# A streaming encoder layer: first loads as fp32 through hardware queues with a cast on chip, and a new place for value projections and the last norm

## What was changed

The first weight block (K of head 0) and the first chunk of tokens come as fp32 into two regions that are not yet in use, RA and MT, through the queues of SyncE and ScalarE; VectorE casts the weights, ScalarE the tokens. GpSimd's transfers (all other weights, the second chunk) now start behind a memset that reads the second of those four weight pieces. The identity, the vectors and the second rotary table are asked for in another order. In the last block of tokens a tile's final norm stands right behind its own sums. In the retention tiles the six V units of the next head are spread otherwise over the tiles: the first one moves from the first tile to the third. Before a new block of tokens, the second half of the down projection is mixed with the Q and K units alone, and the six V units run after it.

```diff
--- before.py
+++ after.py
@@ -945,7 +945,9 @@
                      reads=[f"P{b}", hh.c(t, *cols)], writes=[hh.c(t, *cols)])
                 rel(b)
                 ln_stats(t, nh)
-                if nh == 1:
+                if nh == 1 and s == NST - 1:
+                    fin(s, t)
+                elif nh == 1:
                     if t > 0:
                         fin(s, t - 1)
                     if t == NT - 1:
@@ -957,39 +959,37 @@
 
         mh = STAT.ap(0, 256, F32)
         mhalf = UCAR.ap(128, 1, F32)
-        xc = xTc[0]
-
-        def head_piece(key, i):
-            wi = BLK[key]
-            sl = wslot[0, key]
-            S.dma("pool", f"hw{i}", [(WR.ap(sl * 4096 + 1024 * i, 512, BF16), w_d[wi, :, 512 * i:512 * i + 512])],
-                  writes=[WR.cells(sl * 4096 + 1024 * i, 1024)])
-
-        def x_piece(i):
-            n = CHUNKS[0][0][1]
-            S.dma("pool", f"hx{i}", [(XT.ap(4 * n * i, 2 * n, BF16), xT_d[:, 2 * n * i:2 * n * i + 2 * n])], writes=[xc[0].c((2 * i, 2 * i + 2))])
+        x0 = xTc[0][0]
+        n0 = CHUNKS[0][0][1]
         key0 = W_ORDER[0][1]
         sl0 = wfree.pop(0)
         wnext[0] = 1
         wslot[0, key0] = sl0
         wleft[0, key0] = USES[key0]
+        wst = V3(RA, 0, 4, 512, F32)
+        xst = V3(MT, 0, 4, 2 * n0, F32)
         for i in range(4):
-            head_piece(key0, i)
-            x_piece(i)
-        S.dma("sp", "id", [(scr(0, 0, 128), ident_d[:, :])], writes=[scr.c(0)])
+            S.dma("sp", f"hx{i}", [(xst(i), xT_d[:, 2 * n0 * i:2 * n0 * i + 2 * n0])], writes=[xst.c(i)])
+            S.dma("act", f"hw{i}", [(wst(i), w_d[BLK[key0], :, 512 * i:512 * i + 512])], writes=[wst.c(i)])
         load_cs(0, 0)
+        for i in range(4):
+            o = sl0 * 4096 + 1024 * i
+            S.op("dve", lambda: nc.vector.tensor_copy(out=WR.ap(o, 512, BF16), in_=wst(i)), reads=[wst.c(i)], writes=[WR.cells(o, 1024)])
+            S.op("act", lambda: nc.scalar.activation(out=XT.ap(4 * n0 * i, 2 * n0, BF16), in_=xst(i), func=AF.Copy),
+                 reads=[xst.c(i)], writes=[x0.c((2 * i, 2 * i + 2))])
         o0 = wfree[:]
         del wfree[1:]
+        S.op("pool", lambda: nc.gpsimd.memset(mhalf, -0.5), reads=[wst.c(1)], writes=["mhalf"])
         load_weights()
         load_xT(0, (1,))
         wfree.extend(o0[1:])
         load_weights()
-        load_cs(0, 1, xc[0].c((6, 8)))
+        S.dma("sp", "id", [(scr(0, 0, 128), ident_d[:, :])], writes=[scr.c(0)])
         S.dma("sp", "vec", [(vec.full.rearrange("p a b -> p (a b)"), vec_d[:, :])], writes=[vec.c()])
+        load_cs(0, 1, wc_(0, ("Q", 0)))
         S.dma("sp", "mask", [(maskt.full.rearrange("p a b -> p (a b)"), mask_d[:, :])], writes=[maskt.c()])
         S.dma("sp", "wc", [(wcs.full.rearrange("p a b -> p (a b)"), wc_d[:, :])], writes=[wcs.c()])
         S.dma("sp", "halo", [(haloT.full.rearrange("p a b -> p (a b)"), halo_d[:, :])], writes=[haloT.c()])
-        S.op("dve", lambda: nc.vector.memset(mhalf, -0.5), writes=["mhalf"])
         S.op("dve", lambda: nc.vector.tensor_copy(out=idb(0), in_=scr(0, 0, 128)), reads=[scr.c(0)], writes=[idb.c()])
 
         def run(units):
@@ -1020,7 +1020,7 @@
             for h in range(H):
                 if h + 1 < H:
                     qk, v = units_QK(s, h + 1), units_V(s, h + 1)
-                    fill = [qk[0:2] + v[0:1], qk[2:4], v[1:3], qk[4:6] + v[3:4], qk[6:8], v[4:6]]
+                    fill = [qk[0:2], qk[2:4], qk[4:6] + v[0:1], v[1:3], qk[6:8] + v[3:4], v[4:6]]
                 else:
                     fill = [conv[3 * t:3 * t + 3] for t in range(NT)]
                 for t in range(NT):
@@ -1088,8 +1088,9 @@
             run([unit_down(s, t, 0) for t in range(NT)])
             last = [unit_down(s, t, 1) for t in range(NT)]
             if s + 1 < NST:
-                mix(last, units_QK(s + 1, 0) + units_V(s + 1, 0))
+                mix(last, units_QK(s + 1, 0))
                 release()
+                run(units_V(s + 1, 0))
             else:
                 run(last)
         release()
```

## The computation

```python
def hybrid_layer(x, pos, S0, buf0, chunk_len, w_in, ...):
    proj = x @ w_in                                      # (B, L, 11264)
    q, k, v, g, cb, cc, cx, gr, gc = jnp.split(proj, SPLIT_IDX, axis=-1)
    q = rotary(q.reshape(B, L, H_RET, DK_HEAD), pos)     # 4 heads, key 256, value 512
    k = rotary(k.reshape(B, L, H_RET, DK_HEAD), pos) * (DK_HEAD ** -0.5)
    o, S = retention(q, k, v, S0, chunk_len)             # carried state S, chunks of 64
    o = o * lax.rsqrt(jnp.mean(o * o, axis=-1, keepdims=True) + RMS_EPS)
    r = (jax.nn.silu(g) * o) @ w_ret_out
    u = cc * cx
    conv = ...                                           # causal, depthwise, width 3, on u
    c = (cb * conv) @ w_conv_out
    m = jax.nn.sigmoid(gr) * r + jax.nn.sigmoid(gc) * c
    h = layer_norm(DEEPNORM_ALPHA * x + m @ w_o, ln1_g, ln1_b)
    a, b = jnp.split(h @ w_up, 2, axis=-1)               # d_ff = 2816
    y = layer_norm(DEEPNORM_ALPHA * h + (jax.nn.silu(a) * b) @ w_down, ln2_g, ln2_b)
    return y, S, padded[:, L:]
# 8 prompts of 2048 tokens (S0 = 0) and 32 running streams of 64 tokens, d_model = 1024
```

## Baseline

| what | value |
|---|---|
| time, median of 3 runs | 1631.1 us (1629.7 to 1631.76) |
| the profiled execution: its own time | 1628.35 us |
| the profiled execution: span of its slowest core (of 1614.4 to 1627.3) | 1627.3 us |
| mean granted TensorE clock of that core, share of full | 0.993 |
| TensorE (PE) busy | 1582.0 us, 97% |
| VectorE (DVE) busy | 798.1 us, 49% |
| ScalarE (ACT) busy | 465.2 us, 29% |
| GpSimd (POOL) busy | 267.5 us, 16% |
| transfers of the software queue (cast to bf16) | 151.01 MB, 55.3% of the time of 16 DMA engines |
| transfers of the hardware queue | 47.09 MB, 8.6% of the same |
| PE's share of the chain that ended last | 89% (DMA 5%, DVE 3%, issue 2%) |

### Its profile

The page is one execution under the profiler, slowest core; times in us unless marked ns, Lnnn a source line. Parts: engine busy times, 40 slices in busy tenths (PEclk is TensorE's granted clock), DMA queues, the critical chain, the costliest instruction groups (busy, mean ns, idle before and its releaser), DMA issues.

```text
span 1627.3 us, 27368 instructions; the slowest of 8 cores (1614.4 to 1627.3 us)
## 1 busy us (share of the span) xinstructions
PE 1582.0 (97%) x9288; PEld 875.3 (54%) x9288; DVE 798.1 (49%) x1466; ACT 465.2 (29%) x919; POOL 267.5 (16%) x511
## 2 busy tenths in 40 slices
PE   5899999999999989999999999999999999999997
PEld 2455566655664445555665566444555566556653
DVE  2466673246222756668524622274666852372226
ACT  0455521113110045552111311004555311131100
POOL 2122211012110222221101210022212101121102
PEclk9999999999999999999999999999999999999999
DMA  9755774559853697586465985368855766477521
GB/s 160 130 82 88 170 120 82 93 109 189 146 100 55 129 174 165 103 202 118 84 109 93 185 151 103 53 129 167 196 117 117 145 136 123 79 144 142 104 40 78
DMA packets 61383, 199.86 MB, mean 123 GB/s; under 512 B 6848, under 2 KB 9536, under 8 KB 61248
## 3 DMA queue, kind: packets, MB, share of 16 engines
q0 software_dynamic: 41904, 151.01, 55.3%
q1 hardware_dynamic: 19344, 47.09, 8.6%
HBM read 329.11 MB, written 19.96 MB: 215 GB/s over the span
## 4 chain that ended last, share of the span: by engine, by line
PE 89%; DMA 5%; DVE 3%; issue 2%; POOL 1%; DVEq 0%; ACT 0%; POOLq 0%; ACTq 0%
PE P L906 21%; PE P L552 14%; PE P L720 11%; PE P L799 11%; PE P L938 10%; PE P L821 7%; PE P L517 6%; DMA sb_W<-wb 5%; PE P L869 2%; PE P L674 2%; PE P L622 2%; PE P L652 1%; PE P L618 1%; DVE sb_RA L872 1%; DVE sb_stat L844 1%
## 5 line engine op out<-in xcount | busy, mean ns | idle before, releaser
L906 PE MATMUL P<-sb_R,sb_W 128*128 128x384 bf16 x2112 | 345.7, 326 | 0.0
L552 PE MATMUL P<-sb_W,sb_xT 128*128 128x512 bf16 x1152 | 273.1, 386 | 13.8 <-DMA sb_W<-wb 11.9
L906 PEld LDWEIGHTS P<-sb_R,sb_W 128*128 128x128 bf16 x2112 | 206.3, 98 | 136.0
L188 POOL DMA_DIRECT2D sb_W<-wb x282 | 154.5, 555 | 756.9 <-PE P L906 278.3
L720 PE MATMUL P<-sb_xT,sb_W 128*128 128x384 bf16 x1152 | 196.0, 326 | 0.0
L552 PEld LDWEIGHTS P<-sb_W,sb_xT 128*128 128x128 bf16 x1152 | 111.7, 99 | 145.9 <-issue 26.7
L517 PE MATMUL P<-sb_xT,sb_W 128*128 128x384 bf16 x768 | 142.5, 332 | 17.4 <-DMA sb_xT<-xT 17.2
L720 PEld LDWEIGHTS P<-sb_xT,sb_W 128*128 128x128 bf16 x1152 | 110.9, 98 | 72.0 <-issue 1.2
L814 DVE TENSOR_TENSOR sb_scr<-P,sb_scr 128x384 f32<-128x384 f32 x96 | 53.5, 557 | 192.4 <-PE P L821 161.8
L911 ACT ACTIVATE sb_scr<-P 128x384 f32<-128x384 f32 x132 | 64.8, 491 | 247.5 <-PE P L906 247.5
L799 PE MATMUL P<-sb_xT,sb_W 128*128 128x384 bf16 x768 | 133.1, 326 | 0.0
(11 more groups left out here) (81 smaller groups left out, 1699.1 us busy)
## 6 DMA issues: line engine op xcount, KB each, us to landing
sb_W<-wb POOLq DMA_DIRECT2D x278, 512.0 KB, 8.8
sb_xres<-xp SPq DMA_DIRECT2D x16, 512.0 KB, 9.6
sb_xres<-sret SPq DMA_DIRECT2D x16, 512.0 KB, 14.3
yp<-sb_RA SPq DMA_DIRECT2D x16, 512.0 KB, 3.6
ss_o<-sb_xres SPq DMA_DIRECT2D x16, 512.0 KB, 5.8
sb_lnp<-lnp SPq DMA_DIRECT2D x12, 512.0 KB, 9.8
sb_xT<-xT POOLq DMA_DIRECT2D x5, 768.0 KB, 17.0
sb_cst<-cs SPq DMA_DIRECT2D x6, 384.0 KB, 6.9
```

The source lines that it names most:

```text
L188: self.E[q].dma_start(out=o, in_=i).then_inc(self.dsem[key], 16)
L552: S.pe([(lambda kc=kc: nc.tensor.matmul(P[b][:, :], xtile(s, kc, t), ws[kc // 4][:, kc % 4, :], start=(kc == 0), stop=(kc == 7)), [wc_(s, ...
L906: S.pe([(lambda kc=kc: nc.tensor.matmul(P[b][:, 0:n], w[:, kc, ji * 128:ji * 128 + 128], hT(kc, c0, c0 + n), start=(kc == 0), stop=(kc == 7)),
```

## Measured

Run time went down by 1.3%.

The changed kernel took 1610.45 us (median of 4 runs, 1608.5 to 1610.86) against 1631.14 us (4 runs, 1629.7 to 1631.76) for the kernel before on the same chip: a ratio of 0.9872 with a 95% interval of 0.9855 to 0.9889, 20.7 us less.

What follows compares the result with a forecast made beforehand. The prediction took TensorE to bound the kernel, idle 45.3 of 1627.3 us. Savings of 5 + 11 + 4 + 2.4, about 22 us, less 2 us, gave 1611 us, with 1602 to 1621 in eight of ten cases.

Steps and rivals of the forecast that it cites:

- 5 us at the head: At the start: issuing on two queues at once and larger pieces save 5 of the 17.2 us of token waits.
- 15 us for V: Start and both seams: moving head 1's V units later saves 11 us of weight waits and 4 us of clock.
- 2.4 us at the end: At the end: the last tile's norm no longer queues behind the previous tile's, 1.16 and 1.29 us on the chain.
- The main term: V of head 1, start and seams: its weight waits vanish, 11 us of waits and 4 us of clock.
- 11 us of waits and 4 us of clock: Start and both seams: saved by putting six V units and two tiles before V of head 1's use.
- two readings of the clock: Two of three stretches with V waits: mean clock 0.90 and 0.91, worth some 3 us each.
- third stretch: Last of the three profile stretches with waits for V of head 1; PE idle 4.0 us there.
- 2 us off for three rotary embeddings in a row on VectorE: Retention tiles: three in a row carry a rotary embedding, the first with less PE work beside it; costs 2 us.
- a slower time by them as the main risk: Those retention tiles: VectorE falls behind, PE waits over 3 us in each of nine heads, 1637 us; slower 0.04.

## Review

### Why the prediction was right, and which of its terms were not

The main cause is the wait for the weights of head 1's V projection (six units, one for each tile of 128 tokens, which all need the same two weight blocks). The first of them stood so early in the order that PE ran into the load still under way: once in the first 56 us, and once at each seam between blocks of tokens. At the seams the slots of the weight ring for these two blocks come free only with the last unit of the down projection. At the start all 12 slots are free and the loads were issued by 12.3 us, but the DMA engines, busy all the time from 10 to 55 us (a share of 1.04), had not got through to them. On the slowest core the three places cost 4.2, 3.2 and 3.9 us of waiting for weights, and 2.5, 2.2 and 1.7 us more in the 12 matmuls behind each wait: they took 5.28, 4.99 and 4.44 us at a mean granted clock of 0.50, 0.52 and 0.62, where 12 such matmuls took 2.75 us at the full clock. That is 17.7 us. With nothing changed but the order of the V units in the retention tiles the kernel took 1611.0 us against 1628.67 us, 17.7 us less as well; that the two agree to the tenth is chance, since executions differ by more. The whole change brings 20.7 us.

**The total: 5 us at the head, 15 us for V and 2.4 us at the end, less 2 us.** The forecast was 1611 us, and 1610.45 us were measured. The main term held, but that the total came within 1 us is partly luck: the head alone brought 1.8 us and the new end lost 0.5 us, together 6 us less than forecast, while the V order alone brought 2.7 us more than forecast and the 2 us taken off were not lost.

**V of head 1: 11 us of waits and 4 us of clock.** At the seams the mechanism was right. The forecast read from the program that six slots come free only with the last unit of the down projection, and that some 10 us of work lie between that and the first use; the trace has the release at 568.1 us and the second block there at 585.2 us, 17.1 us later, 4.6 us of them before GpSimd issues the load. Six V units behind the down projection, or two tiles more of retention, fill that gap: with the former alone the kernel took 1615.93 us, 12.7 us less, and the wait at the first seam fell to 0.56 us. Either mends the seams, only the order in the tiles mends the start, and the two do not add. For the wait at the start the forecast gave no cause; the release of slots has no part in it. The term that was too small is the clock. The waits for these blocks were 11.3 us, as forecast, but the lower clock cost 6.4 us and not 4: the forecast's two readings of the clock, some 3 us each, already made 6, and its third stretch ended at 1120 us, in the midst of the slow matmuls (1118.6 to 1123.0 us). The waits also struck the cores unequally (spans of 1614.4 to 1627.3 us), and the time is that of the slowest: by the V order alone the three stretches that hold the waits became 15.3 us shorter in the median over the cores. Now the cores lie within 3.2 us.

**5 us at the head, from two queues and larger pieces.** This step failed. The forecast said itself that 1 MB read takes the DMA engines the same time with a cast or without (151.01 MB of bf16, twice that read, in 55.3% of the span of 1627.3 us, and 47.09 MB of fp32 in 8.6% of it: some 336 GB/s read both times), and then hoped for a gain from the way of issue. The first matmul came at 10.8 us in place of 9.8 us, behind a cast, and the last piece of the first chunk at 15.9 us in place of 18.1 us; then PE waited 2.2 us for the Q weights, which stood behind the first chunk, and the V units of head 0 ran on from 34.0 us in place of 33.3 us on the slowest cores. From 10 to 40 us the DMA engines were busy at 1.01 to 1.07 of their time in the kernel before and at 0.98 to 1.05 with the new head alone. Put into the kernel before by itself, the new head took 1626.9 us against 1628.67 us: 1.8 us less (ratio 0.9988, 0.9977 to 0.9999). With GpSimd's queue opened at the same time as the two new ones, it took 1634.31 us against 1631.03 us.

**2.4 us at the end, from the last tile's norm no longer behind the one before it.** This step failed. The forecast took away the 2.4 us that stood on the chain and left out what they had covered: while VectorE normed the tile before, GpSimd worked out the reciprocal root of this one. Without that work in between, VectorE waits 0.85 us in five of the six tiles (0.54 us in the other); a tile takes it 5.24 us against PE's 4.75 us, and it reaches the last sum 2.3 us later. The end behind that sum is 1.8 us shorter. On balance the stretch from the last up projection to the end grew from 67.6 to 68.1 us on the slowest cores; with the old place put back in the changed kernel it is 67.6 us again.

**2 us off for three rotary embeddings in a row on VectorE, and a slower time by them as the main risk.** It did not show. In the changed kernel the stretches from one block's up projection to the next one's are 526.0 us on all eight cores, and PE's waits for VectorE on the slowest core are 3.6 us in total against 4.9 us before.

What stays open is how the last 3 us divide, from the V order alone to the whole. They are there: on one chip the V order alone took 1611.0 us (1609.16 to 1611.64) and the changed kernel with the old place of the last norm 1608.06 us (1607.81 to 1608.68). They can only come from the head and the second placement of V; the latter has 0.2 and 0.4 us at the two seams by the traces. The head's share can't be read from the start: its median is 0.6 us shorter than with the V order alone after the whole change, and 1.6 us with the old place of the last norm, which has no effect there, so executions differ by 1 us.

### What to carry to other kernels

A consumer that stalls on a load was mended here by one line that moves it later among work that is ready: find the event that lets the load start (at the seams the release of a slot), measure from there to the landing (17 us), and see that more work than that stands between. With the DMA engines busy all the time, other queues for the first load brought 1.8 us, and a third queue opened at once let the pieces that are needed first come at 26.6 us in place of 14.9 us. Before a wait or an operation is taken off the end of a chain, look at what another engine did meanwhile.

### What the runs showed of the hardware that was not expected

GpSimd's scale-and-add on 128x1 elements took 1.28 us when it started 0.06 us after VectorE's 1.28 us operation on 128x1024 elements with two operands in on-chip memory, and ended with it; over all its 36 executions the median is 0.19 us. The Trainium skill has this in "SBUF — State Buffer", section "SBUF: two separate sides": VectorE with two such inputs and a GpSimd operation that reads the same memory lock each other out, whichever starts second. The trace agrees; in the one tile of the tail where the GpSimd operation started 0.02 us ahead of VectorE's (1574.68 against 1574.70 us) it took 0.19 us, and its successor 1.39 us in place of 0.55 us. By an estimate from the rows of the tail, VectorE's wait of 0.85 us there comes of this: at 0.19 and 0.55 us the two GpSimd operations would have ended at some 1596.3 us, before VectorE's own operation at 1596.6 us; no run took the two apart.

With the three queues of the new head open at once, the first chunk and its weights were complete at 26.6 us, 8.5 us later than with one queue in order and 11.7 us later than with the third queue held back, although the same bytes were asked for. In 4 us of that time the three queues moved 97, 104 and 102 packets, and 0.46, 0.27 and 0.18 MB.
